# Prompt attention by whole 128-token tiles instead of pairs of 64-token chunks

**Trace summary.** The page is one execution under the profiler, slowest core; times in us unless marked ns, Lnnn a source line. Parts: engine busy times, 40 slices in busy tenths (PEclk is TensorE's granted clock), DMA queues, the critical chain, the costliest instruction groups (busy, mean ns, idle before and its releaser), DMA issues.

```text
span 1886.5 us, 27617 instructions
## 1 busy us (share of the span) xinstructions
PE 1759.1 (93%) x11500; PEld 1479.2 (78%) x11500; DVE 598.8 (32%) x1074; ACT 444.0 (24%) x782; POOL 230.5 (12%) x293
## 2 busy tenths in 40 slices
PE   8999999999999999999999999997988888887884
PEld 8999999998888888999999998886545444454441
DVE  5000102433233333166134438566222211111116
ACT  6221225532222222221132115111111111111113
POOL 0003300000011001000000000001222222222220
PEclk9999999999999999999999999998999999999996
DMA  4222233244345445357535244125999999999987
GB/s 154 93 93 94 77 99 101 94 155 151 111 137 178 150 122 193 126 180 270 183 137 197 88 162 147 68 73 208 384 419 419 419 420 419 418 418 419 420 331 286
DMA packets 159478, 406.33 MB, mean 215 GB/s; under 512 B 20341, under 2 KB 102133, under 8 KB 134778
## 3 DMA queue, kind: packets, MB, share of 16 engines
q1 hardware_dynamic: 137402, 344.22, 49.3%
q0 software_dynamic: 21952, 60.34, 8.4%
HBM read 340.62 MB, written 79.60 MB: 223 GB/s over the span
## 4 chain that ended last, share of the span: by engine, by line
PE 89%; issue 4%; DMA 3%; DVE 3%; DVEq 1%; ACT 0%; SPq 0%; ACTq 0%; POOLq 0%
PE ps L1933 17%; PE ps L1935 16%; PE ps L1934 16%; PE ps L2235 12%; PE ps L2131 8%; PE ps L2257 6%; PE ps L2222 2%; PE ps L2236 2%; PE ps L2246 1%; PE ps L2022 1%; PE ps L2032 1%; PE ps L2033 1%; PE ps L1946 1%; DMA SG<-feat 1%; PE ps L2169 1%
## 5 line engine op out<-in xcount | busy, mean ns | idle before, releaser
L1933 PE MATMUL ps<-XH,WH 128*128 128x384 f32 (+1 forms) x1152 | 382.7, 332 | 0.0
L1935 PE MATMUL ps<-XH,WL 128*128 128x384 f32 (+1 forms) x1152 | 377.0, 327 | 0.0
L1934 PE MATMUL ps<-XL,WH 128*128 128x384 f32 (+1 forms) x1152 | 376.9, 327 | 0.0
L2235 PE MATMUL ps<-E,XT 128*64 128x256 f32 x1024 | 249.8, 400 | 74.7 <-issue 73.8
L2236 PE MATMUL ps<-E,XT 128*64 128x256 f32 x1024 | 251.2, 401 | 0.0
L2235 PEld LDWEIGHTS ps<-E,XT 128*64 128x64 f32 x1024 | 142.4, 144 | 132.9 <-issue 82.4
L1933 PEld LDWEIGHTS ps<-XH,WH 128*128 128x128 f32 x1152 | 216.1, 188 | 17.0 <-issue 15.1
L1934 PEld LDWEIGHTS ps<-XL,WH 128*128 128x128 f32 x1152 | 216.4, 188 | 0.0
L1935 PEld LDWEIGHTS ps<-XH,WL 128*128 128x128 f32 x1152 | 216.2, 188 | 0.0
L1933 PE MATMUL ps<-WH,XH 128*128 128x256 f32 (+2 forms) x648 | 184.7, 285 | 4.7 <-DVE XL L1381 4.7
L1387 DVE TENSOR_TENSOR WL<-RAW,WH 128x2048 fp32r<-128x2048 f32 (+1 forms) x34 | 78.1, 2297 | 348.1 <-ACT WH L1113 348.0
(11 more groups left out here) (331 smaller groups left out, 2360.1 us busy)
## 6 DMA issues: line engine op xcount, KB each, us to landing
E<-in_exp_w_dram SPq DMA_DIRECT2D x192, 1024.0 KB, 21.3
RAW<-in_w_in_dram SPq DMA_DIRECT2D x29, 1024.0 KB, 7.8
feat<-OF POOLq DMA_DIRECT2D x20, 1088.0 KB, 8.3
SG<-feat SPq DMA_DIRECT2D x24, 544.0 KB, 4.7
tokd<-OT POOLq DMA_DIRECT2D x10, 1024.0 KB, 7.3
cbuf<-feat SPq DMA_DIRECT2D x16, 544.0 KB, 6.1
X<-in_x_prompt_dram SPq DMA_DIRECT2D x16, 512.0 KB, 3.8
VR<-tokd SPq DMA_DIRECT2D x32, 256.0 KB, 3.0
```

What stands on the lines that cost most here:

```text
L1933: pe.matmul(out, hi, mhi, start=start, stop=False)
L1934: pe.matmul(out, hi, mlo, start=False, stop=False)
L1935: return pe.matmul(out, lo, mhi, start=False, stop=stop)
L2235: pe.matmul(ps[0:BR, 2 + b, 0:DE], XT[b][:, turned(k), :], E1[s][:, 1, k, :], start=(k == 0), stop=(k == KD - 1))
```

**Starting point.**

| what | value |
|---|---|
| time, median of 3 | 1884.92 us |
| lowest and highest | 1884.51 and 1889.01 us |
| profiled execution: its span (it has no time of its own beside it) | 1886.5 us |
| TensorE matmuls, busy | 1759.1 us, 93% |
| VectorE, ScalarE, GpSimd, busy | 598.8, 444.0, 230.5 us |
| chain that ended last, TensorE's share | 89% |
| DMA, mean | 215 GB/s |

**Task.**

```python
b = jnp.cumsum(ac, axis=3)                  # log decays, summed inside a chunk of c = 64
b_last = b[:, :, :, -1:, :]
q_t = qc * jnp.exp(b)
k_t = kc * jnp.exp(-b)
k_end = kc * jnp.exp(b_last - b)
att = jnp.where(mask, jnp.einsum('nbhcd,nbhsd->nbhcs', q_t, k_t), 0.0)
o_intra = jnp.einsum('nbhcs,nbhse->nbhce', att, vc)

def step(s, inp):
    q_i, k_i, v_i, d_i = inp
    o_i = jnp.einsum('bhcd,bhde->bhce', q_i, s)
    s = d_i[:, :, 0, :, None] * s + jnp.einsum('bhcd,bhce->bhde', k_i, v_i)
    return s, o_i
```

**Modification.** The running sum of the log decays of the prompt now restarts at every 128 tokens instead of every 64. q and k are scaled by the decay relative to the tile's middle (token 63): q by the exponential of the sum minus its value there, k by the inverse. The key for the state update is scaled relative to the tile's end. A tile has one state update over 128 tokens, and one state product, which uses q scaled on GpSimd (`QD`) by the decay from the tile's start to its middle; the first tile of a head has no state product. The decays kept for the states (`elast`) are written by ScalarE instead of GpSimd, and the mask of the score keeps the whole lower triangle.

```diff
         S0 = sb("S0", [P, DV])
-        SR = [sb(f"SR{i}", [P, DV]) for i in range(6)]
+        SR = [sb(f"SR{i}", [P, DV]) for i in range(NSR)]
+        QD = [sb(f"QD{i}", [P, P]) for i in range(2)]
...
-        def chunk_of(i, b):
-            return (i // NT * NFULL + i % NT) * 2 + b
+        def prompt_tile(i):
+            return i // NT * NFULL + i % NT
         def state_in(n):
-            return S0 if n % NCHUNK == 0 else SR[(n - 1) % 6]
+            return S0 if n % NFULL == 0 else SR[(n - 1) % NSR]
...
             pool.drain()
-            pool.memset(mf[0:CHUNK, CHUNK:P], 0.0)
...
             pool.drain()
-            pool.memset(seg[:, 0:SEQ].rearrange("p (c t) -> p c t", t=CHUNK)[:, :, 0:1], 0.0)
+            pool.memset(seg[:, 0:SEQ].rearrange("p (c t) -> p c t", t=P)[:, :, 0:1], 0.0)
             pool.memset(seg[:, SEQ:NTOK].rearrange("p (c t) -> p c t", t=DEC_T)[:, :, 0:1], 0.0)
-            pool.drain().then_inc(g_sg, 1)
+            pool.drain().then_inc(g_c, 1)
-            def keep_decay(h):
-                pool.wait_ge(g_e, h + 1)
-                pool.tensor_copy(elast[:, h, 0:NCHUNK], eb[h % 2][:, 0:SEQ].rearrange("p (c t) -> p c t", t=CHUNK)[:, :, CHUNK - 1])
-                pool.tensor_copy(elast[:, h, NCHUNK:], eb[h % 2][:, SEQ:NTOK].rearrange("p (c t) -> p c t", t=DEC_T)[:, :, DEC_T - 1])
-                pool.drain().then_inc(g_el, 1)
-            keep_decay(0)
             store_f(NTC + 1)
-            for h in range(1, HEADS):
-                keep_decay(h)
...
+            def decay_q(i):
+                h, j = i // NT, i % NT
+                if j in (0, NFULL):
+                    return
+                if i == 1:
+                    pool.wait_ge(g_el, HEADS)
+                if i >= 2:
+                    pool.wait_ge(g_o, i - 1)
+                pool.wait_ge(g_in[i % 4], 32 * (i // 4 + 1))
+                pool.tensor_scalar(QD[prompt_tile(i) % 2][:], QKT[i % 4][:, 0, :], elast[:, h, 2 * j:2 * j + 1], None, ALU.mult).then_inc(g_q, 1)
                     s = slot_of(w, f, g)
+                    if s is not None and is_step(s - 1):
+                        decay_q(s - 1)
...
                 act.wait_ge(g_b, h * 2 + 1)
-                act.activation(eb[b][:], cs[:], ACT.Exp, scale=1.0 / TAU)
-                act.activation(t1[b][:], cs[:], ACT.Exp, scale=-1.0 / TAU)
+                act.activation(elast[:, h, 0:NCHUNK], cs[:, 0:SEQ].rearrange("p (c t) -> p c t", t=CHUNK)[:, :, CHUNK - 1], ACT.Exp, scale=1.0 / TAU)
+                act.activation(elast[:, h, NCHUNK:], cs[:, SEQ:NTOK].rearrange("p (c t) -> p c t", t=DEC_T)[:, :, DEC_T - 1], ACT.Exp, scale=1.0 / TAU).then_inc(g_el, 1)
+                act.wait_ge(g_b, h * 2 + 2)
+                act.activation(t1[b][:], eb[b][:], ACT.Exp, scale=-1.0 / TAU)
+                act.activation(eb[b][:], eb[b][:], ACT.Exp, scale=1.0 / TAU)
...
-            csp = cs[:, 0:SEQ].rearrange("p (c t) -> p c t", t=CHUNK)
+            csp = cs[:, 0:SEQ].rearrange("p (c t) -> p c t", t=P)
                 if h == 0:
-                    dve.wait_ge(g_sg, 1)
+                    dve.wait_ge(g_c, 1)
...
                 b = h % 2
-                dve.tensor_tensor(zz[b][:, 0:SEQ].rearrange("p (c t) -> p c t", t=CHUNK), csp[:, :, CHUNK - 1:CHUNK].to_broadcast([P, NCHUNK, CHUNK]), csp, ALU.subtract)
+                dve.tensor_tensor(zz[b][:, 0:SEQ].rearrange("p (c t) -> p c t", t=P), csp[:, :, P - 1:P].to_broadcast([P, NFULL, P]), csp, ALU.subtract)
+                dve.tensor_tensor(eb[b][:, 0:SEQ].rearrange("p (c t) -> p c t", t=P), csp, csp[:, :, CHUNK - 1:CHUNK].to_broadcast([P, NFULL, P]), ALU.subtract)
+                dve.tensor_copy(eb[b][:, SEQ:NTOK], cs[:, SEQ:NTOK])
...
                     if s == 1:
-                        dve.wait_ge(g_c, 1)
+                        dve.wait_ge(g_c, 2)
                         dve.copy_predicated(attm[j % 2][:], mp[:], ps[:, 3, 0:P]).then_inc(g_am, 1)
-                        for b in range(2):
-                            n, c = chunk_of(i, b), 2 * j + b
-                            dve.wait_ge(g_u, n + 1)
-                            if n >= 6:
-                                old_h, old_c = (n - 6) // NCHUNK, (n - 6) % NCHUNK
-                                if old_c == NCHUNK - 1:
-                                    dve.wait_ge(g_sv, 16 * (old_h + 1))
-                                else:
-                                    dve.wait_ge(g_o, old_h * NT + (old_c + 1) // 2 + 1)
-                            dve.drain()
-                            dve.scalar_tensor_tensor(out=SR[n % 6][:], in0=state_in(n)[:], scalar=elast[:, h, c:c + 1], in1=ps[:, 4 + b, 0:DV],
-                                                     op0=ALU.mult, op1=ALU.add).then_inc(g_s, 1)
+                        n = prompt_tile(i)
+                        dve.wait_ge(g_u, n + 1)
+                        if n >= NSR:
+                            old_h, old_j = (n - NSR) // NFULL, (n - NSR) % NFULL
+                            if old_j == NFULL - 1:
+                                dve.wait_ge(g_sv, 16 * (old_h + 1))
+                            else:
+                                dve.wait_ge(g_o, old_h * NT + old_j + 2)
+                        dve.drain()
+                        dve.scalar_tensor_tensor(out=SR[n % NSR][:], in0=state_in(n)[:], scalar=elast[:, h, 2 * j + 1:2 * j + 2], in1=ps[:, 4 + n % 2, 0:DV],
+                                                 op0=ALU.mult, op1=ALU.add).then_inc(g_s, 1)
...
                     if j < NFULL:
+                        n = prompt_tile(i)
                         pe.wait_ge(g_kc, i + 1)
-                        for b in range(2):
-                            n, lo = chunk_of(i, b), b * CHUNK
-                            if n >= 2:
-                                pe.wait_ge(g_s, n - 1)
-                            pe.matmul(ps[:, 4 + b, 0:DV], ket[i % 3][lo:lo + CHUNK, :], VR[r][lo:lo + CHUNK, 0, :], start=True, stop=True).then_inc(g_u, 1)
+                        if n >= 2:
+                            pe.wait_ge(g_s, n - 1)
+                        pe.matmul(ps[:, 4 + n % 2, 0:DV], ket[i % 3][:], VR[r][:, 0, :], start=True, stop=True).then_inc(g_u, 1)
...
                     if j < NFULL:
-                        n = chunk_of(i, 0)
-                        pe.wait_ge(g_s, n + 1)
-                        pe.matmul(ps[:, 6, 0:DV], attm[j % 2][:], VR[r][:, 0, :], start=True, stop=False)
-                        pe.matmul(ps[0:CHUNK, 6, 0:DV], QKT[r][:, 0, 0:CHUNK], state_in(n)[:], start=False, stop=True)
-                        pe.matmul(ps[CHUNK:P, 6, 0:DV], QKT[r][:, 0, CHUNK:P], state_in(n + 1)[:], start=False, stop=True).then_inc(g_o, 1)
+                        n = prompt_tile(i)
+                        last = pe.matmul(ps[:, 6, 0:DV], attm[j % 2][:], VR[r][:, 0, :], start=True, stop=(j == 0))
+                        if j:
+                            pe.wait_ge(g_s, n)
+                            pe.wait_ge(g_q, n - h)
+                            last = pe.matmul(ps[:, 6, 0:DV], QD[n % 2][:], state_in(n)[:], start=False, stop=True)
+                        last.then_inc(g_o, 1)

```

More of the change, by code:

```diff
@@ L48 @@
 RING = 4
+NSR = 4
 def rows_of(tile):
@@ L377, in trunk @@
         g_w, g_rg = sem("gla_weights_in"), sem("gla_r_gain")
-        g_a, g_zc, g_z, g_b, g_e, g_el, g_sg = (
-            sem(f"gla_{n}") for n in ("decay_product", "decay_copied", "decay_ln", "decay_sum", "decay_exp", "decay_kept", "segments"))
+        g_a, g_zc, g_z, g_b, g_e, g_el = (
+            sem(f"gla_{n}") for n in ("decay_product", "decay_copied", "decay_ln", "decay_sum", "decay_exp", "decay_kept"))
         q_st, k_st = sem("gla_q_stored"), sem("gla_k_stored")
@@ L384, in trunk @@
         g_ap, g_am, g_o = (sem(f"gla_{n}") for n in ("scores", "scores_masked", "out"))
+        g_q = sem("gla_q_decayed")
         g_kz, g_ud, g_sd = sem("gla_sample_masked"), sem("gla_sample_update"), sem("gla_sample_state")
@@ L643, in store_state @@
             def store_state(h):
-                sp.wait_ge(g_s, NCHUNK * (h + 1))
-                sp.dma_start(gla_p[0, 0][h], SR[(NCHUNK * (h + 1) - 1) % 6][:]).then_inc(g_sv, 16)
+                sp.wait_ge(g_s, NFULL * (h + 1))
+                sp.dma_start(gla_p[0, 0][h], SR[(NFULL * (h + 1) - 1) % NSR][:]).then_inc(g_sv, 16)
             def store_sample_state(h):
@@ L774, in _ @@
                 if w == W_CONV:
-                    sp.wait_ge(g_c, 1)
+                    sp.wait_ge(g_c, 2)
                     load_sample(0)
@@ L1162, in decay_start @@
                     act.wait_ge(ev_d, 6 * (h - 1))
-                    act.wait_ge(g_el, h - 1)
                 for g, (t0, tn) in enumerate(TG):
@@ L1193, in slot @@
                     if s == 0:
-                        act.wait_ge(g_c, 1)
+                        act.wait_ge(g_c, 2)
                     if s >= 11 and (s - 11) % NT == 0:
```

**Predicted.** The prediction took TensorE to bound the attention steps; 1884.9 us before, minus 1.0 net gain on TensorE, plus 0.5 for the decay preparation, gave about 1884.4 us, no change, range 1879.0 to 1889.5.

**After the run.** New time over old: 0.9891, so faster.

The kernel after takes 1866.2 us (median; 1865.31 to 1866.81), before 1884.72 us: a ratio of 0.9891 with an interval of 0.9879 to 0.9902, so 1.1% faster. Timed again beside the kernel before, it took 1866.45 us against 1885.98, a ratio of 0.9896 (0.9879 to 0.9912). The predicted time was 1884.4 us (range 1879.0 to 1889.5), no change.

What follows compares the result with a forecast made beforehand.

Steps and rivals of the forecast that it cites:

- What bounds the steps: Attention steps, about 440 to 750 us: TensorE is busy 60.00 of 60 us, so only its time counts unless something arrives late.
- The failed step: TensorE's prompt steps: full products replace side-by-side pairs at about 0.63 us each; update changes nothing, state products lose 1.1 us.
- the slower case: State product waits for GpSimd's scaled q, stalling 0.33 us in each of 28 steps: about 1894 us; slower had chance 0.13.
- GpSimd's scaled q: Attention steps: GpSimd gains 28 scalings of q, a slot ahead of their use; nearly idle, so no cost counted.
- The decay preparation: VectorE gains one full-size subtraction per head, ScalarE waits; only the first head might cost TensorE around 1 us, half counted.
- The first tile of each head: On TensorE, the first tile of each of four heads drops its state product: 4 x 0.59 = 2.4 us gained.

**Why the prediction was wrong.**

The main cause: TensorE loses time at each switch between the full 128 x 128 shape and a part of it, and the change takes four switches out of most steps of a prompt tile, or three where a sample's update of 32 rows follows. With the state update and the state product given as halves again, and all else of the change kept, the kernel took 1886.32 us, against 1866.45 with full products and 1885.98 before the change. In time the shapes carry the whole gain, within the noise (ratio to before 0.9989 to 1.0008); of the 22.5 us by which the stretch from the first to the last score product shrank, they carry 19.8.

**What bounds the steps.** The prediction said that TensorE's time alone counts between 440 and 750 us. That was right: this stretch shrank by 22.5 us, the profiled span by 21.4, and the profile after names no wait of TensorE's matmuls in it.

**The failed step: "One full update and one full state product should therefore cost about 0.63 us each: nothing from the first, minus 0.04 us for the second".** It was right that each pair of halves ran side by side and that its columns cost as much as one full product. It was wrong to take the 0.62 us of the full product between the two pairs as what a full product costs. That product paid at both of its ends. Among full neighbours it takes 0.43 us, 0.21 to 0.22 us for each of two passes (an f32 product stands in the trace as two records, called passes here). The score ahead of the updates paid at one end. So the loss counted as nothing was 0.49 us a step: score, update and masked product together took 1.58 us before and 1.09 after in the steps shown, some 15.7 of the 22.5 us over 32 steps. With the update alone in halves, the pass of the update before the switch back takes 0.31 us, and the first pass of the masked product behind it 0.32, instead of 0.22: some 0.1 us on each side of a switch. The timeline of before had the right price: two transposes of one pass each, of 128 columns in full shape, went from 611.19 to 611.41 us, 0.11 us each, so a pass over 256 columns at that rate takes 0.22 us, and a product of two passes 0.44.

A half product of 16 columns, put between two full ones, shows that the switch is what costs: the kernel took 1883.34 us with it, 9.1 us more than with a full one of the same 16 columns (1874.24); the stretch took 9.2 us more, 0.29 us for a switch there and back in each of 32 tiles. Part-shaped products in a row do not pay each time, as the sample tiles show for 32 columns. In the sample tiles before the change, 8 state products of 32 columns, 16 passes that run two by two, lasted from 515.33 to 517.18 us, 0.23 us for each two; in the middle of the row it is 0.22, the rate of a full pass, and the last two take 0.32 ahead of the full shape:

```profile
515.33 1.92 PE L2041 MATMUL ps<-Sd,qz 128*32 128x256 f32 x16
517.18 0.45 PE L1933 MATMUL ps<-XH,WH 128*128 128x384 f32 x1
```

The Trainium skill, TensorEngine Tiling (Array Packing), Key Properties, says that changing the tiling mode, not just the tile, drains TensorE. This case's trace agrees: each switch here costs about 0.1 us before and 0.1 us behind it. By that rule the direction of the outcome could have been forecast.

**Busy time read as work.** The matmuls were busy for 60.00 of 60 us before and after, since a matmul's record lasts into the next one's start. The loss stood in the weight loads: in the same 60 us they were busy for 50.71 us before and 54.18 after, and from 440 to 750 us the idle time ahead of the masked product's loads was 9.6 us before, 9.3 of it "issue" (a wait for nothing that the profile shows), and 1.7 after. With both products in halves again it was 9.6 once more. The prediction saw 0.33 us of such idle time a step ahead of the state products, and used it as the price of a possible stall in the slower case; it was time that the change would give back. The Trainium skill, Perfetto Trace Analysis, Identifying the Most-Contended Engine, warns that the busy share of matmuls is not a good measure of how close a kernel is to its limit, and points to that of the weight loads, beside the share of peak. These numbers agree.

**GpSimd's scaled q.** TensorE does not wait for it, as forecast: 28 scalings of about 0.61 us each, and the trace names no wait of TensorE for them. The slower case, a stall of 0.33 us in each of 28 steps and about 1894 us, did not come.

**The decay preparation.** Half a microsecond was counted, half of an estimated 1 us that no run shows: the first score starts at 437.0 us before, and at 437.2 and 436.5 in two profiles after.

**The first tile of each head.** 2.4 us were counted for four state products less. With both products in halves in all other tiles, 2.7 us of the stretch's gain remain, which fits; no run took these four alone, and in the time they do not show, for that kernel was not faster than the one before (ratio 0.9989 to 1.0008).

**What stays open.** The stretch gains 22.5 us and the medians 18.5 and 19.5. The kernel before runs from 1884.2 to 1889.9 us, the kernel after from 1865.3 to 1867.4, and the part behind the stretch takes 1138.7 to 1142.9 us in the profiles of all these kernels. Before has one profile, of one of its longer executions: a span of 1886.5 us, where its spans run from 1882.5 to 1888.2. Where these 3 to 4 us lie was not found. The price of a switch was taken apart for 64 rows; for 64 columns only the growth of the neighbours shows it.

**What to carry to other kernels.**

Price a matmul by the distance between starts among neighbours of its own shape, and count the switches of shape in an instruction stream: two half products side by side cost no more columns than one full product, but between full ones they bring two switches with them. Where small part-shaped products must stand between full ones, put those of one shape together; a row of them kept its rate here (32 columns), though no run moved any. A stretch in which matmuls are busy all the time can still have slack, and here the idle time of the weight loads showed it.

**What the runs showed of the hardware.**

A switch between 128 x 128 and a 64-row or 64-column shape made both the pass ahead of it and the pass behind it about 0.1 us longer: 0.38 us a tile for the update in halves (64 rows, there and back), 0.29 us for the half product of 16 columns over the full one. With the state product in halves (64 columns) the masked product ahead took 0.52 us for 0.43, and the first matmul behind 0.28 for 0.18. Inside a row of products of 128 x 32, run two by two, each two passes over 256 columns took 0.22 us, as long as one full pass. A full product with only 16 columns among full ones still cost 0.22 us a tile: 0.14 us itself, and 0.08 us on the product behind it (0.51 us for 0.43).
